# Convolution layers' input projection by a seven-product scheme seeded in PSUM

### What is the reference?

```python
def mixer_b(h, w_in, w_conv, w_out):
    bg, cg, xs, z = jnp.split(h @ w_in, 4, axis=-1)      # each (b, s, D_INNER)
    xc = cg * xs
    xp = jnp.pad(xc, ((0, 0), (CONV_W - 1, 0), (0, 0)))  # left pad: causal
    conv = w_conv[0] * xp[:, 0:s, :]
    for k in range(1, CONV_W):
        conv = conv + w_conv[k] * xp[:, k:k + s, :]
    y = bg * conv * jax.nn.silu(z)
    return y @ w_out

# in the layer loop: h = rmsnorm(x, norm_g[i]); x = x + mixer(h, ...); at the end rmsnorm(x, final_g)
```

### Which lines change?

The 2x2 block form of the product is taken by Strassen's scheme (in Winograd's arrangement of sums): the inner sum is halved, the tokens are halved, and the output channels go in pairs (u = 0: C with X, u = 1: Z with B), so that a tile has 2 x 7 products of 4 matmuls each. Sums of partial products are made in PSUM: a copy by ScalarE or a sum by VectorE is written into a bank, and the next product adds to it. The sums of weight quarters (four per tile, bf16, 128x1024 each) are made by VectorE one tile ahead, those of the hidden state (four per stage, 128x2048) by VectorE during the stage before. The taps now run over 1024 tokens at once. The first block of the output projection takes 14 of 16 inner blocks first for both halves, then the last 2. The order of the weight columns is changed on the host.

```diff
 # TensorE, convolution stage
-                    for j in range(KI):
-                        W = wait_tile((s, "b", j)).rearrange("p (m k c) -> p m k c", m=4, k=KD)
-                        for tb in range(NTB):
...
-                            for m, mi in (("C", 1), ("X", 2), ("Z", 3), ("B", 0)):
-                                b = bank_for((s, m, j, tb))
-                                for k in range(KD):
-                                    i = e.matmul(banks[b][:, :], lhsT=W[:, mi, k, :], rhs=hT[:, k, t0:t0 + TB], start=(k == 0), stop=(k == KD - 1))
-                                i.then_inc(full[b], 1)
...
+                    e.wait_ge(h_done, N.h[s, 1, KD - 1])
+                    e.wait_ge(hsum_done, 4 * (s - a_count(s)) + 4)
                     for j in range(KI):
+                        W = quarters(wait_tile((s, "b", j)))
+                        S = quarters(wsum[j % 2])
+                        e.wait_ge(wsum_vec, 4 * b_tile(s, j))
+
+                        def product(name, u, left, right, fresh):
+                            b, _ = N.psum[s, name, u, j]
+                            for k in range(4):
+                                i = e.matmul(banks[b][:, :], lhsT=left[:, u, k, :], rhs=right[:, k, :], start=(fresh and k == 0), stop=(k == 3), skip_group_check=True)
+                            i.then_inc(full[b], 1)
+
+                        def m1(u):
+                            bank_for((s, "a1", u, j))
+                            product("a1", u, W[:, Q11], hq[0][0], True)
+                        def m5(u):
+                            bank_for((s, "e", u, j))
+                            product("e", u, S[:, 0], hsum[0], True)
+                        def m6(u):
+                            wait_emptied((s, "a1", u, j))
+                            product("b1", u, S[:, 1], hsum[1], False)
+                        def m2(u):
+                            product("a2", u, W[:, Q12], hq[1][0], False)
+                        def m7(u):
+                            wait_emptied((s, "b1", u, j))
+                            product("b2", u, S[:, 2], hsum[2], False)
+                        def m3(u):
+                            product("c", u, S[:, 3], hq[1][1], False)
+                        def m4(u):
+                            wait_emptied((s, "b2", u, j))
+                            product("b3", u, W[:, Q22], hsum[3], False)
+
+                        m1(0)
+                        m5(0)
+                        m1(1)
+                        m5(1)
+                        m6(0)
...
+                        m2(0)
...
+                        m6(1)
+                        m7(0)
+                        m2(1)
+                        m3(0)
+                        m7(1)
+                        m4(0)
+                        m3(1)
+                        m4(1)
 # ScalarE, per tile
+                        for u in range(2):
+                            a = wait_full((s, "a1", u, j))
...
+                            e.activation(out=banks[b][:, :], in_=banks[a][:, :], func=AF.Copy).then_inc(emptied[a], 1)
+                            b = wait_full((s, "e", u, j))
...
+                            e.activation(out=tm[u][:, :], in_=banks[b][:, :], func=AF.Copy).then_inc(emptied[b], 1)
...
 # VectorE
+            def weight_sums(sx, j):
+                n = b_tile(sx, j)
+                slot, m, _ = N.tile[sx, "b", j]
+                W, S = quarters(wbuf[slot]), quarters(wsum[j % 2])
+                e.wait_ge(w_in[slot][0], m)
+                e.tensor_tensor(out=S[:, 0], in0=W[:, Q21], in1=W[:, Q22], op=ALU.add).then_inc(wsum_vec, 1)
+                e.tensor_tensor(out=S[:, 2], in0=W[:, Q11], in1=W[:, Q21], op=ALU.subtract).then_inc(wsum_vec, 1)
+                e.wait_ge(wsum_vec, 4 * n - 3)
+                e.tensor_tensor(out=S[:, 1], in0=S[:, 0], in1=W[:, Q11], op=ALU.subtract).then_inc(wsum_vec, 1)
+                e.wait_ge(wsum_vec, 4 * n - 1)
+                e.tensor_tensor(out=S[:, 3], in0=W[:, Q12], in1=S[:, 1], op=ALU.subtract).then_inc(wsum_vec, 1)
...
                     for j in range(KI):
+                        n = b_tile(s, j)
...
+                        seed_c(0, j)
+                        if j:
+                            finish_y(j - 1)
+                        seed_c(1, j)
+                        output_22(0, j)
...
+                        b = wait_full((s, "c", 0, j))
...
+                        e.tensor_tensor(out=xcb[:, TB + 2:T + 2], in0=banks[b][:, :], in1=tm[0][:, :], op=ALU.mult).then_inc(emptied[b], 1)
+                        output_22(1, j)
+                        b = wait_full((s, "b3", 0, j))
+                        wait_emptied((s, "a2", 0, j))
+                        e.tensor_tensor(out=xcb[:, 2:TB + 2], in0=banks[b][:, :], in1=c_copy[:, :], op=ALU.mult).then_inc(emptied[b], 1)
+                        if j < KI - 1:
+                            weight_sums(s, j + 1)
...
+                        e.tensor_tensor(out=tsz[1], in0=tm[1][:, :], in1=tsz[1], op=ALU.mult).then_inc(gate1_done, 1)
+                        b = wait_full((s, "b3", 1, j))
...
+                        e.tensor_tensor(out=tsz[0], in0=banks[b][:, :], in1=tsz[0], op=ALU.mult).then_inc(emptied[b], 1)
...
+                        e.scalar_tensor_tensor(out=conv[:, :], in0=xcb[:, 1:T + 1], scalar=cst[:, w1:w1 + 1], in1=conv[:, :], op0=ALU.mult, op1=ALU.add).then_inc(tap1_done, 1)
+                        e.wait_ge(tap1_done, n)
+                        e.scalar_tensor_tensor(out=conv[:, :], in0=xcb[:, 0:T], scalar=cst[:, w0:w0 + 1], in1=conv[:, :], op0=ALU.mult, op1=ALU.add).then_inc(conv_done, 1)
+                    finish_y(KI - 1)
 # VectorE, output projection of the stage before
+                            if not is_a(s + 1) and 4 <= k < 6:
+                                hidden_sums(s + 1, 2 * (k - 4) + tb)
+                            if not is_a(s + 1) and (k, tb) == (7, 0):
+                                weight_sums(s + 1, 0)
```

More of the change, by code:

```diff
@@ L43 @@
 LAST_BLOCKS = ((0, TB), (TB, PC), (TB + PC, PC))
+BA, BB, BC, BE = (0, 4), (1, 5), (2, 6), (3, 7)
+Q11, Q12, Q21, Q22 = range(4)
 def is_a(s):
@@ L68, in __init__ @@
         self.held = -1
+        self.y = {}
+        self.y_ops = 0
         self._walk()
@@ L133, in _walk @@
                             self.take((s, m, j, tb))
+                        self.y[s, j, tb] = self.y_ops = self.y_ops + 1
                         if s == 0 and 2 <= j < 10:
@@ L146, in _walk @@
                     n += 1
-                    for tb in range(NTB):
-                        for m in ("C", "X", "Z", "B"):
-                            self.take((s, m, j, tb))
+                    for u in range(2):
+                        for part, bank in (("a1", BA), ("a2", BA), ("e", BE), ("b1", BB), ("b2", BB), ("b3", BB), ("c", BC)):
+                            self.take((s, part, u, j), bank[u])
                         if j == 0:
-                            self.take((s, "root", tb))
-                            self.root[s, tb] = len(self.root) + 1
-                    self.tile_end[s, "b", j] = (s, "B", j, NTB - 1)
+                            self.take((s, "root", u), BE[u])
+                            self.root[s, u] = len(self.root) + 1
+                    self.y[s, j] = self.y_ops = self.y_ops + 1
+                    self.tile_end[s, "b", j] = (s, "b3", 1, j)
+                self.bank = 0
             if s < LAST:
@@ L208, in build_program @@
         sq = [sb(f"sq{i}", [128, TB], F32) for i in range(2)]
+        c_copy = sq[0]
         acc = [sb(f"acc{i}", [128, TB], F32) for i in range(2)]
@@ L216, in build_program @@
         rstdt = sb("rstdt", [128, NTC], F32)
[L217 to L220, removed]
+        xcb = sb("xcb", [128, T + 2], F32)
+        wsTs = [xcb[:, i * TB:(i + 1) * TB].bitcast(BF16).rearrange("p (a c) -> p a c", a=NTC) for i in range(2)]
+        gate = sb("gate", [128, T], F32)
+        tsz = [gate[:, i * TB:(i + 1) * TB] for i in range(2)]
         tm = [sb(f"tm{i}", [128, TB], F32) for i in range(2)]
-        ta = [sb(f"ta{i}", [128, TB], F32) for i in range(2)]
-        junk = [ta[i][:, 0:TB // 2].bitcast(BF16) for i in range(2)]
+        conv = sb("conv", [128, T], F32)
+        junk = [conv[:, i * TB:i * TB + TB // 2].bitcast(BF16) for i in range(2)]
         halo = sb("halo", [128, 2, KI, 2], F32)
         banks = [es.enter_context(nc.psum_tensor(f"bank{i}", [128, 512], F32)) for i in range(8)]
-        wextra = v_sb[:, 0:2, :].rearrange("p a c -> p (a c)")
+        v_flat = v_sb[:, :, :].rearrange("p a c -> p (a c)")
+        wextra = v_flat[:, 0:4096]
+        wsum = [v_flat[:, i * 4096:(i + 1) * 4096] for i in range(2)]
+        hsum = [v_flat[:, 8192 + i * 2048:8192 + (i + 1) * 2048].rearrange("p (k t) -> p k t", k=4) for i in range(4)]
+        hq = [[hT[:, 4 * i:4 * i + 4, tb * TB:(tb + 1) * TB] for tb in range(2)] for i in range(2)]
         wbuf = [wslot[i][:, :] for i in range(NSLOT)] + [wextra]
```

(184 more changed lines are left out.)

4 lines of the change are left out of this document (removed).

### What did one profiled run look like?

How to read it: one execution, slowest core, us unless ns; L and a number is a source line. 1 busy time by engine, 2 the same in 40 slices (tenths; PEclk the granted TensorE clock), 3 DMA queues, 4 the chain that set the end, 5 groups by cost and what they waited for, 6 DMA issues and landing times.

```text
span 2060.3 us, 28998 instructions; the slowest of 8 cores (2058.3 to 2060.3 us)
## 1 busy us (share of the span) xinstructions
PE 2043.2 (99%) x9996; PEld 958.1 (47%) x9996; DVE 1043.4 (51%) x1509; ACT 656.2 (32%) x1398; POOL 84.8 (4%) x164
## 2 busy tenths in 40 slices
PE   8999999999999999999999999999999999999998
PEld 4444444444444444444444444444444444444446
DVE  4276506664555545455504663266554556465545
ACT  6532272113323224322163114511143322332322
POOL 0000000000000000000000000000000000000000
PEclk9999999999999999999999999999999999999999
DMA  8734344353444344344434344343443444355352
GB/s 176 172 64 79 68 81 75 69 103 66 78 82 74 71 81 82 69 75 83 78 69 80 66 79 80 64 82 63 81 82 70 75 83 78 68 121 123 71 94 82
DMA packets 40492, 171.87 MB, mean 83 GB/s; under 512 B 3104, under 2 KB 19616, under 8 KB 23712
## 3 DMA queue, kind: packets, MB, share of 16 engines
q0 software_dynamic: 23040, 151.01, 40.8%
q1 hardware_dynamic: 17312, 19.03, 2.9%
HBM read 312.63 MB, written 8.39 MB: 156 GB/s over the span
## 4 chain that ended last, share of the span: by engine, by line
PE 97%; ACT 1%; DMA 1%; DVE 1%; issue 0%; DVEq 0%; ACTq 0%; SPq 0%
PE bank L437 43%; PE bank L412 21%; PE bank L451 19%; PE bank L321 10%; PE bank L474 2%; PE bank L422 1%; DMA x_sb<-x 1%; PE bank L343 0%; ACT v_sb L528 0%; ACT ta L527 0%; DVE x_sb L666 0%; ACT y_sb L534 0%; ACT rstd L498 0%; DVE y_sb L691 0%; DVE x_sb L783 0%
## 5 line engine op out<-in xcount | busy, mean ns | idle before, releaser
L437 PE MATMUL bank<-hT,wslot 128*128 128x512 bf16 x4096 | 886.0, 379 | 0.1
L437 PEld LDWEIGHTS bank<-hT,wslot 128*128 128x128 bf16 x4096 | 400.2, 98 | 484.1 <-issue 2.6
L412 PE MATMUL bank<-hT,wslot 128*128 128x512 bf16 x2048 | 462.9, 379 | 0.0
L451 PE MATMUL bank<-y_sb,wslot 128*128 128x512 bf16 x1792 | 387.9, 379 | 0.0
L412 PEld LDWEIGHTS bank<-hT,wslot 128*128 128x128 bf16 x2048 | 195.2, 98 | 212.6 <-issue 0.3
L451 PEld LDWEIGHTS bank<-y_sb,wslot 128*128 128x128 bf16 x1792 | 175.2, 98 | 210.5
L748 DVE TENSOR_TENSOR wx<-bank,tm 128x512 f32<-128x512 f32 x128 | 88.5, 692 | 239.3 <-PE bank L437 198.6
L585 ACT ACTIVATE tsz<-bank 128x512 f32<-128x512 f32 x128 | 76.4, 597 | 363.0 <-PE bank L412 356.8
L513 ACT ACTIVATE sq<-x_sb 128x512 f32<-128x512 f32 (+1 forms) x126 | 77.7, 617 | 305.8 <-DVE x_sb L768 277.1
L609 ACT ACTIVATE tm<-bank 128x512 f32<-128x512 f32 x128 | 76.2, 595 | 301.2 <-PE bank L437 276.7
L321 PE MATMUL bank<-wslot,hT 128*128 128x512 bf16 x768 | 167.3, 379 | 0.0
(11 more groups left out here) (63 smaller groups left out, 1156.3 us busy)
## 6 DMA issues: line engine op xcount, KB each, us to landing
wslot<-wt POOLq DMA_DIRECT2D x127, 1024.0 KB, 9.1
wslot<-wt POOLq DMA_DIRECT2D x32, 512.0 KB, 8.4
x_sb<-x SPq DMA_DIRECT2D x8, 1024.0 KB, 15.0
out<-x_sb SPq DMA_DIRECT2D x9, 512.0 KB, 3.1
out<-x_sb SPq DMA_DIRECT2D x14, 256.0 KB, 2.7
wsb_sb<-wsb SPq DMA_DIRECT2D x2, 1024.0 KB, 8.7
v_sb<-wt POOLq DMA_DIRECT2D x1, 1024.0 KB, 15.4
cst_sb<-cst SPq DMA_DIRECT2D x1, 148.0 KB, 9.2
```

The lines of the kernel that those rows point to most:

```text
L412: i = e.matmul(banks[b][:, :], lhsT=W[:, jj, mi, k, :], rhs=hT[:, k, t0:t0 + TB], start=(k == 0), stop=(k == KD - 1))
L437: i = e.matmul(banks[b][:, :], lhsT=W[:, mi, k, :], rhs=hT[:, k, t0:t0 + TB], start=(k == 0), stop=(k == KD - 1))
L451: i = e.matmul(banks[b][:, :], lhsT=W[:, dd, c, :], rhs=y_sb[:, c, tb * TB:(tb + 1) * TB], start=(c == 0), stop=(c == KI - 1))
```

### How fast was the old version?

| | before |
|---|---|
| time, median of 3 runs | 2062.53 us (2062.15 to 2062.95) |
| profiled execution: time | 2062.18 us |
| profiled execution: span of the slowest core | 2060.3 us |
| TensorE matmul busy | 2043.2 us, 99% of the span |
| VectorE busy | 1043.4 us, 51% |
| ScalarE busy | 656.2 us, 32% |
| chain that ended last | TensorE 97% |
| granted TensorE clock, 8 cores | 0.998 to 0.999 |

### What happened to the run time?

Change in run time: +3.1%.

With the change the kernel takes 2126.73 us (median of 4 runs, 2123.71 to 2130.26) against 2062.53 us before (median of 3): 1.0312 times as long, 95% interval 1.0290 to 1.0334. It is 64 us slower.

What follows compares the result with a forecast made beforehand. TensorE was taken to bound the convolution stages; fewer matmuls would give back 111 us, but with waits for weight sums 60 tiles lose 0.56 us each and four gain 1.73: 34 − 7 = 27 us slower, 2090 us, range 2066 to 2130 us.

Steps and rivals of the forecast that it cites:

- The side: Whole kernel: slower by over 0.2%, chance 0.82; faster by over 0.2% 0.13; within 0.2% 0.05.
- 512 matmuls fewer: Convolution stages: 56 matmuls per tile instead of 64, giving back 111 us over 64 tiles if TensorE never paused.
- 60 pauses inside stages: Tiles that don't open a stage: TensorE stands still 2.3 us in each, a net loss of 0.56 us per tile.
- The serial chain: Within a tile: twelve products 10.38 us, handover 0.27, C·X product 0.69, four sums 2.8, waits some 0.3; about 14.4 us.
- The price of a sum: VectorE's weight sums: 0.69 to 1.22 us each, lower bound taken; upper bound, about 2217 us, one chance in ten.
- the four tiles that open a stage: First tile of each convolution stage: sums made earlier, so no wait; each gains 1.73 us, 7 us in all.
- The strongest way to the other side: Each tile: sums and handovers 1 us cheaper, tile 13.4 us, kernel 2029 us; faster by over 0.2% had chance 0.13.

### Why was the prediction wrong, and where it was right?

The side was right: slower. The size was not: 27 us were forecast, with 2090 us the likeliest; it is 64 us. That 2126.7 us still lies inside the stated range of 2066 to 2130 us is luck, for what brought it there is a cost that no term of the prediction held.

**Main cause of the measured time.** At the start of each of the 64 tiles TensorE waits about 2 us for weight sums. For 60 of them VectorE, as its instructions are ordered, begins these sums only when the twelfth of the fourteen products of the tile before is done. The pauses cost 135 us, more than the 111 us of matmuls that the scheme saves, and they make the granted clock fall to half for a stretch in about one tile of three, another 40 us. Moving the same sums to earlier places in VectorE's order, with no other edit, brought the kernel from 2126.7 to 1960.0 us, 102 us under the kernel before.

The account, for the slowest cores of the two profiled executions (span 2060.3 and 2126.4 us, 66 us apart; 14.24 us is a tile at full clock, 12.11 us are its 56 matmuls):

| term | us | from |
|---|---|---|
| 512 matmuls fewer, 0.216 us each | −111 | forecast as −111 |
| 60 pauses inside stages, 14.24 − 12.11 = 2.13 us each | +128 | forecast as 60 x 2.3 = +138 |
| 4 pauses at a stage's start, 1.84 us each | +7 | forecast as none |
| granted clock: four stages' projections, first matmul to last, 945.5 us; 905.1 us with the pauses filled by useless matmuls | +40 | forecast as none |
| sum | +64 | of 66 |

**The serial chain was read rightly, and its size nearly.** The prediction summed twelve products, a handover, the C·X product, four sums and a restart to a tile of 14.4 us; at full clock it is 14.24.

**The price of a sum was bounded rightly.** From f32 rows it was put between 0.69 and 1.22 us and taken at the lower end; it is 0.68 to 0.69 us. The bf16 sums of the hidden state, 128x2048, took 1218 ns and a product of f32 inputs of 128x1024 took 1220 ns: from bf16 inputs VectorE made twice as many results in the same time. The Trainium skill, "VectorE: DVE Perf Modes", section "Side-by-side: where the cycles go for N=2048 bf16", puts 2048 bf16 elements at two results a cycle at about 1224 ns; the trace agrees, with 1218.

**The step that failed is the one left out: what a pause does to TensorE's clock.** The prediction took every matmul at 0.216 us and priced a pause as idle time alone. With the change the clock fell in 18 to 22 of each core's 60 steps from tile to tile, and such a step takes 15.94 us instead of 14.24. With nine useless matmuls in each pause, and the waits and VectorE's work unchanged, the clock stayed whole and the kernel took 2088.9 us. Between that and 2126.7 us lie 38 us, the price of the clock, 0.63 us for each pause on top of its 2.13. In the convolution stages of the kernel before TensorE never paused, but the first 20 us of that trace held a warning. On every core TensorE waits there, up to some 13 us after the start, for the first weights or inputs. Here are core 0 and core 1: the matmuls that end that wait (the number in brackets), and the stretch from 10 to 20 us by windows (last column but two: the granted clock).

```profile
13.10 3.18 PE L321 MATMUL bank<-wslot,y_sb 128*128 128x256 bf16 x16 [2.33 <-DMA wslot<-wt]
10.00:20.00 10.00, 7.13 (x39) 4.32 (x38) 4.72 (x4) 3.53 (x6) 0.53 (x1) 0.83 1.00 246
...
12.70 1.91 PE L321 MATMUL bank<-wslot,y_sb 128*128 128x256 bf16 x16 [1.81 <-DMA wslot<-wt]
10.00:20.00 10.00, 7.54 (x56) 5.04 (x54) 4.42 (x4) 2.87 (x5) 0.53 (x1) 1.00 1.04 280
```

Four cores waited 2.19 to 2.50 us and show a clock of 0.83; the other four waited 1.72 to 1.84 us and show 1.00. These rows don't show that the wait was the cause, but the forecast pauses of 2.3 us lie among those after which the clock fell, so the prediction should have carried this as a rival with a price: 0.17 of 10 us is 1.7 us for a fall, and 60 pauses would cost 102 us at most, an estimate from these rows. Measured were 1.7 us a fall, and a fall in about one pause of three.

**A smaller miss: the start of a stage.** The prediction said that the four tiles that open a stage have their sums made earlier and gain 1.73 us each. Their sums stand near the end of the output projection before, behind VectorE's own work there, and TensorE waits 1.84 us for them too: 64 waits in the trace, not 60.

```profile
483.79 1.02 PE L464 MATMUL bank<-hT,wslot 128*128 128x512 bf16 x4 [1.84 <-DVE v_sb L764]
```

The over-sized pauses (10 us) and this (7 us) nearly cancel, so the clock is almost the whole error that is left.

**The strongest way to the other side** was put as sums and handovers that come 1 us cheaper per tile. They did not. The large lever was elsewhere: the idle time that VectorE has earlier in the tile, where all four sums fit. By the sum of its instructions' times, 12.05 us, VectorE's work would barely fit into a tile of 12.11 us; its records overlap, and in the measured tile of 12.09 us it was busy for 11.1.

### What carries over to other kernels?

Work that an engine does one step ahead is only hidden if it stands in that engine's order before the operations that wait for the end of the step; look at what precedes it in the queue, not at the engine's idle share, which was 37% over this kernel. Price a recurring pause of TensorE as the pause and, as a rival of its own, as what the granted clock does after it: here 0.63 us on average for a pause that lengthened a tile by 2.13; and look for a pause anywhere in the trace before, in its first microseconds too, to see what the clock did after it. To tell the two apart, fill the pause with matmuls that nobody reads and leave the wait alone.

### What did the runs show of the hardware that was not expected?

Pauses of about the same length, one in every tile, didn't all have the same effect: the clock fell in 22 tiles of 60 on the slowest core and in 18 on another, mostly in every third tile. Why it was these and not the others stays open. It fell not in a pause but after it: in the convolution stages of all eight cores each fall of the granted clock began 0.1 to 1.4 us after TensorE had started again. In a tile looked at closely, the group that began 0.9 us after the restart was the first to take longer, 1.52 us for 1.03. At half clock the matmuls were 0.43 us apart, at full clock 0.216. Single pauses of 1.84 to 1.87 us, the ones at the start of a stage that are left with the sums moved earlier, were followed by no fall on any core. In that kernel VectorE was busy for 89% of a stage without holding TensorE up once inside it.
